# Output projection and expert-choice top-k merged into one stage of a hybrid layer, with the projection's weights loaded a stage earlier

### What is the reference?

```python
x  = x + gate1 * (concat(yf, yr) @ w_out)         # yf: Fourier half, yr: retention half
h2 = rmsnorm(x, norm2_g) * (1 + scale2) + shift2
aff = softmax(h2 @ w_router)                      # 16 experts
cap = 2 * t // 16                                 # 128 latent tokens, 32 context tokens
gates, idx = top_k(aff.T, cap)
xs = h2[idx]
y = ((silu(xs @ w_gate) * (xs @ w_up)) @ w_down) * gates    # per expert, 1024 x 2816
x = x + gate2 * scatter_add(y, idx)
```

### What was edited?

`w_out`, the router's weights and the retention half of the first two tiles are loaded while the Fourier stage runs, into buffers that both stages hold; the projection starts with the retention half. The router's product is taken from the rows ahead of the normalisation, with its weights scaled beforehand, and the factor and the shift are put in after it. Top-k moves into the same stage: the latent rows (48 partitions) are picked in 16 rounds that start after the eighth tile, with the two context tiles' work on VectorE between them, and the context rows get 4 rounds of their own on 16 partitions of 256 elements. The addition of `xt` moves from GpSimd to VectorE. The ring of expert weights is now first loaded in the expert stage, all of it but two loads behind the wait for the gather. The first expert's rows are turned through eight PSUM regions, with VectorE and ScalarE taking turns.

```diff
+        stack_o = ExitStack()
+        rawo = sb("rawo", [P, NK, D], F32, stack_o, side="right")
+        rawc = sb("rawc", [P, 2, NK, P], F32, stack_o, side="right")
+        wr = sb("wr", [P, NK, E], F32, stack_o, side="right")
+        yf = sb("yf", [P, N], F32, stack_o, side="right")
+        KO = [4, 5, 6, 7, 0, 1, 2, 3]
+        HALF = [slice(4, 8), slice(0, 4)]
+        d_raw = [sem(f"d_raw{i}") for i in range(NK)]
+        d_wr, d_early = sem("d_wr"), [sem("d_early0"), sem("d_early1")]
+        catv = catT.rearrange("(k p) n -> p k n", p=P)
...
+                        if first:
+                            for k in KO:
+                                sp.dma_start(rawo[:, k, :], io["w_out"][0, k * P:(k + 1) * P, :]).then_inc(d_raw[k], 16)
+                            for t in range(2):
+                                sp.dma_start(rawc[:, t, HALF[0], :], catv[:, HALF[0], t * P:(t + 1) * P]
+                                             ).then_inc(d_early[t], 16)
+                            sp.dma_start(wr[:], io["w_router"][0].rearrange("(k p) e -> p k e", p=P)).then_inc(d_wr, 16)
...
                     store(H - 1)
-                    sp.wait_ge(c_out, 16 + 16 * H)
...
                 def _(sp):
+                    sp.wait_ge(c_out, 16 + 16 * H)
+                    for t in range(2):
+                        sp.dma_start(rawc[:, t, HALF[1], :], catv[:, HALF[1], t * P:(t + 1) * P]).then_inc(d_cat[t], 16)
+                        sp.dma_start(xt[:, t, :], x_rows(t)).then_inc(d_x[t], 16)
+                    for t in range(T):
+                        if t + 2 < T:
+                            sp.wait_ge(d_clo, 2 * t + 2)
+                            sp.dma_start(rawc[:, t % 2, :, :], catv[:, :, (t + 2) * P:(t + 3) * P]).then_inc(d_cat[t % 2], 16)
+                        sp.wait_ge(d_x1, t + 1)
+                        sp.dma_start(acc[t * P:(t + 1) * P, :], x1[:, t % 2, :]).then_inc(d_st[t % 2], 16)
+                        if t + 2 < T:
+                            sp.dma_start(xt[:, t % 2, :], x_rows(t + 2)).then_inc(d_x[t % 2], 16)
+                        sp.wait_ge(d_xn, t + 1)
+                        sp.dma_start(xn2[t * P:(t + 1) * P, :], xn[:, t % 2, :]).then_inc(d_st[t % 2], 16)
                     for sm in d_st:
-                        sp.sem_inc(sm, 32)
-                    for k in range(NK):
-                        if k < 2:
-                            sp.dma_start(rawc[:, k, :, :], catv[:, :, k * P:(k + 1) * P]).then_inc(d_cat[k], 16)
-                        sp.dma_start(rawo[:, k, :], io["w_out"][0, k * P:(k + 1) * P, :]).then_inc(d_raw[k], 16)
-                    sp.dma_start(wr[:], io["w_router"][0].rearrange("(k p) e -> p k e", p=P)).then_inc(d_wr, 16)
-                    def step(n, slot):
-                        if inside(n, 0):
-                            if not isinstance(n, int) or n >= 2:
-                                sp.wait_ge(d_x1, n - 1)
-                            if isinstance(n, int) and n >= TS:
-                                src = io["x_prompt"][0, (n - TS) * P:(n - TS + 1) * P, :]
-                            else:
-                                src = io["x_sample"][0, bass.ds(n * P, P), :]
-                            sp.dma_start(xt[:, slot, :], src).then_inc(d_x[slot], 16)
-                        if inside(n, 2) and (not isinstance(n, int)):
-                            sp.wait_ge(d_clo, 2 + n + 1)
-                            sp.dma_start(rawc[:, slot, :, :], catv[:, :, bass.ds((n + 2) * P, P)]).then_inc(d_cat[slot], 16)
-                        elif inside(n, 2):
-                            sp.wait_ge(d_clo, 2 + n + 1)
-                            sp.dma_start(rawc[:, slot, :, :], catv[:, :, (n + 2) * P:(n + 3) * P]).then_inc(d_cat[slot], 16)
-                        if inside(n, -1):
-                            sp.wait_ge(d_xn, n)
-                            for dst, src in ((acc, x1), (xn2, xn)):
-                                sp.dma_start(dst[bass.ds((n - 1) * P, P), :], src[:, 1 - slot, :]).then_inc(d_st[1 - slot], 16)
-                    schedule(sp, step)
-                    for sm in d_st:
-                        sp.wait_ge(sm, 32 + 32 * T // 2)
+                        sp.wait_ge(sm, 32 * T // 2)
                 @block.tensor
...
+                    def shift_rows():
+                        pe.wait_ge(d_wr, 16)
+                        for r in range(2):
                             for k in range(NK):
-                                if isinstance(n, int) and n == 0:
-                                    pe.wait_ge(d_lo, k + 1)
-                                for half in range(2):
-                                    for a, b in ((0, 0), (0, 1), (1, 0)):
-                                        mm = pe.matmul(ops[slot][:, half * 512:(half + 1) * 512], ca[a][:, slot, k, :],
-                                                       wo[b][:, k, half * 512:(half + 1) * 512],
-                                                       start=(k == 0 and a == b), stop=(k == NK - 1 and a == 1))
-                                if isinstance(n, int) and n == 0 and k in (5, 7):
-                                    gate_rows(k // 6)
-                            mm.then_inc(d_mm, 1)
-                        if inside(n, -3):
-                            t = n - 3
-                            if isinstance(n, int) and t == 0:
-                                pe.wait_ge(d_wr, 16)
-                            pe.wait_ge(d_h2, 1 + t + 1)
-                            pe.wait_ge(d_lc, t + 1)
-                            for k in range(NK):
-                                mm = pe.matmul(lg[:, 0:E], h2T[:, 1 - slot, k, :], wr[:, k, :], start=(k == 0),
-                                               stop=(k == NK - 1))
-                            mm.then_inc(d_lg, 1)
-                        if inside(n, -2):
-                            t = n - 2
-                            pe.wait_ge(d_xn, t + 1)
-                            pe.wait_ge(d_h2, t + 1)
-                            if isinstance(n, int) and t == 0:
-                                pe.wait_ge(d_bcc, 2)
-                            for k in range(NK):
-                                mm = pe.transpose(trs[:, k * P:(k + 1) * P], xn[:, slot, k * P:(k + 1) * P], ident[:])
-                            mm.then_inc(d_tr, 1)
-                    schedule(pe, step)
+                                mm = pe.matmul(lg[:, r * E:(r + 1) * E], modT[:, 3, k, r:r + 1].broadcast_to([P, P]),
+                                               wr[:, k, :], start=(k == 0), stop=(k == NK - 1))
+                        mm.then_inc(d_sr, 1)
+                    def transposes(t):
+                        pe.wait_ge(d_x1, t + 1)
+                        if t == 0:
+                            pe.wait_ge(d_bcc, 2)
+                        for k in range(NK):
+                            mm = pe.transpose(trs[:, k * P:(k + 1) * P], x1[:, t % 2, k * P:(k + 1) * P], ident[:])
+                        mm.then_inc(d_tr, 1)
+                    def partials(t):
+                        pe.wait_ge(d_xT, t + 1)
+                        if t == 0:
+                            pe.wait_ge(d_src, 1)
+                            pe.wait_ge(d_tab, 1)
+                        else:
+                            pe.wait_ge(d_lc, t)
+                        for k in range(NK):
+                            j = k % 4
+                            mm = pe.matmul(lg[32 * j:32 * j + 32, 0:P], wrA[:, req(t), k, :], x1T[:, k, :],
+                                           start=(k < 4), stop=(k >= 4), skip_group_check=True)
+                        mm.then_inc(d_part, 1)
+                    def logits(t):
+                        pe.wait_ge(d_parts, t + 1)
+                        pe.matmul(lg[:, P:P + E], parts[:], fold4[:], start=True, stop=True).then_inc(d_lg, 1)
+                    for n in range(T):
+                        if n >= 2:
+                            pe.wait_ge(d_gx, n - 1)
+                        if n == 1:
+                            pe.wait_ge(d_bcc, 1)
+                        for kk, k in enumerate(KO):
+                            if kk % 4 == 0:
+                                pe.wait_ge(d_clo, 2 * n + kk // 4 + 1)
+                            if n == 0:
+                                pe.wait_ge(d_lo, kk + 1)
+                            for half in range(2):
+                                for a, b in ((0, 0), (0, 1), (1, 0)):
+                                    mm = pe.matmul(ops[n % 2][:, half * 512:(half + 1) * 512], ca[a][:, n % 2, k, :],
+                                                   wo[b][:, k, half * 512:(half + 1) * 512],
+                                                   start=(kk == 0 and a == b), stop=(kk == NK - 1 and a == 1))
+                            if n == 0 and kk in (5, 7):
+                                gate_rows(rows[kk // 6], kk // 6, 1 + kk // 6)
```

(244 more changed lines are left out.)

206 lines of the change are left out of this document (35 added, 171 removed).

### Where does the old version spend its time?

One profiled execution on the slowest core, in us unless ns is written; L12 is line 12 of the kernel. 1 busy time (PEld: TensorE's weight loads), 2 busy tenths in 40 slices (PEclk: granted clock), 3 DMA queues, 4 the chain that ended last, 5 costly groups with the idle time before them and its releaser, 6 DMA issues. The chain is left out here.

```text
span 3225.4 us, 50784 instructions
## 1 busy us (share of the span) xinstructions
PE 3049.0 (95%) x20599; PEld 2638.2 (82%) x20599; DVE 1034.3 (32%) x1959; ACT 692.2 (21%) x1150; POOL 347.1 (11%) x444
## 2 busy tenths in 40 slices
PE   8999998989399999999999999999999999999994
PEld 2699997668298888888888888888888888888883
DVE  1334332132533333333333233333323333333322
ACT  2222221133112111211122111222211121112212
POOL 1234332022100000000000000000000000000002
PEclk9899999989599999999999999999999999999997
DMA  8311102053566877869686876869687786968684
GB/s 320 125 37 31 37 25 66 31 179 132 176 206 214 294 231 259 264 204 303 207 285 225 274 254 220 290 201 299 214 294 230 261 262 205 302 206 288 214 278 145
DMA packets 483307, 668.27 MB, mean 207 GB/s; under 512 B 14689, under 2 KB 418993, under 8 KB 480050
## 3 DMA queue, kind: packets, MB, share of 16 engines
q1 hardware_dynamic: 476978, 644.45, 59.7%
q0 software_dynamic: 6144, 20.98, 2.8%
HBM read 633.39 MB, written 31.98 MB: 206 GB/s over the span
## 5 line engine op out<-in xcount | busy, mean ns | idle before, releaser
L1365 PEld LDWEIGHTS psG<-X,rawW 128*128 128x128 f32 x5632 | 772.5, 190 | 74.3 <-issue 73.4
L1365 PE MATMUL psG<-X,rawW 128*128 128x160 f32 x5632 | 814.8, 303 | 2.1 <-issue 1.3
L1365 PE MATMUL psU<-X,rawW 128*128 128x160 f32 x5632 | 793.7, 299 | 0.0
L1365 PEld LDWEIGHTS psU<-X,rawW 128*128 128x128 f32 x5632 | 774.5, 190 | 0.0
L1446 ACT ACTIVATE wD_hi<-rawW 128x1024 fp32r<-128x1024 f32 x352 | 353.1, 1050 | 1313.6 <-PE psP L1384 1286.1
L1493 DVE TENSOR_TENSOR wD_lo<-rawW,wD_hi 128x1024 fp32r<-128x1024 f32 x352 | 415.1, 1220 | 558.3 <-ACT wD_hi L1446 558.3
L1498 DVE TENSOR_TENSOR hf<-sg,psU 128x320 f32<-128x320 f32 x176 | 85.9, 488 | 940.8 <-issue 863.3
L1379 PE MATMUL psS<-wD_hi,hid_hi 128*128 128x512 f32 x704 | 240.2, 422 | 0.0
L1379 PE MATMUL psS<-wD_hi,hid_lo 128*128 128x512 f32 x704 | 220.9, 394 | 0.0
L1379 PE MATMUL psS<-wD_lo,hid_hi 128*128 128x512 f32 x704 | 218.0, 391 | 0.0
L1522 POOL DMA_INDIRECT xgS<-xn,gi x16 | 17.5, 1096 | 1758.2 <-DVE gi L1490 1721.9
(11 more groups left out here) (216 smaller groups left out, 2810.0 us busy)
## 6 DMA issues: line engine op xcount, KB each, us to landing
rawW<-in_w_gate SPq DMA_DIRECT2D x176, 1024.0 KB, 8.0
rawW<-in_w_up SPq DMA_DIRECT2D x176, 1024.0 KB, 11.1
rawW<-in_w_down SPq DMA_DIRECT2D x176, 1024.0 KB, 5.2
wm<-in_w_mod SPq DMA_DIRECT2D x24, 1024.0 KB, 5.0
raw<-in_w_in SPq DMA_DIRECT2D x32, 192.0 KB, 2.5
rawc<-catT SPq DMA_DIRECT2D x10, 512.0 KB, 5.8
acc<-x SPq DMA_DIRECT2D x10, 512.0 KB, 2.7
xn<-xn SPq DMA_DIRECT2D x10, 512.0 KB, 4.1
```

The source lines that it names most:

```text
L1365: mm = pe.matmul(out[:, f, 0:C], w[:, k, f * P:(f + 1) * P], X[:, odd, k, :], start=(k == 0), stop=(k == NK - 1), skip_group_check=True)
```

### How long did it take before?

| | before |
|---|---|
| median of 3 runs | 3227.38 us (3224.41 to 3227.96) |
| the profiled execution, and its span | 3227.47 us, span 3225.4 us |
| PE matmul busy | 3049.0 us (95%) |
| DVE busy | 1034.3 us (32%) |
| ACT busy | 692.2 us (21%) |
| POOL busy | 347.1 us (11%) |
| data moved | 668.27 MB, mean 207 GB/s |

### What was predicted before the run?

TensorE (95% busy) bounds the kernel except from about 797 to 886 us, where router tail, top-k, gather and X do. Indices 22 us plus 1 us from X against the gather give 23 us: 3204 us, 8 in 10 between 3192 and 3217.

### Faster or slower?

The kernel after takes 3192.75 us (median of 4 runs, 3190.36 to 3198.23) against 3225.89 us of the kernel before in the same comparison: a ratio of 0.99, 95% interval 0.9883 to 0.9917, or 33.1 us less. The profiled executions span 3193.2 and 3225.4 us, 32.2 us apart.

A forecast was written before the change was run, and what follows sets the result against it.

The forecast's parts named there:

- The start's gain is spent within the projection: Projection: first matmul about 7 us earlier, lost again before the tenth tile ends, its matmuls still ending near 797 us.
- The indices 22 us earlier: Top-k behind the projection: six of sixteen rounds move beside the context tiles, indices ready at about 846 instead of 868 us.
- X (the first expert's rows, turned) 4 to 5 us shorter, the gather 3 to 4 us longer: Expert start: X 7 instead of 12 us through eight banks; gather perhaps 3 to 4 us more, sharing its queue with weight loads.
- The rival, that the weights can't be caught up: Expert weights: 12 MB not caught up at 207 GB/s, costing about 30 us, ending near 3234 us; chance of slower 0.03.
- What follows the first expert product of the same length: Expert stage: 2339 us over 176 steps of 13.3 us, no lasting stall expected and no gain there in the sum.

### Why was the prediction right, and the term that it left out?

The time fell by 33.1 us where 23 were forecast (3204 us, measured 3192.75). That is 0.75 us inside the range of 3192 to 3217, and two of the four executions lay below it: the range held, but the sum lacked a term. The path from the last projection product to the first expert product is the main cause: it took 89.7 us before (796.7 to 886.4) and takes 62.5 us after (798.7 to 861.2). As the projection ended 2.0 us later, 25.2 us of this reach the end.

- **The start's gain is spent within the projection: right.** The first product came 7.8 us earlier, and the last one still ended at 798.7 us, against the 797 forecast. The forecast gave two reasons, the shift rows (the shift times the router's weights, about 4 us) and a pace of 13 to 14 us a tile as before. The shift rows took 3.64 us. The pace was a little lower, 12.85 us from tile to tile against 13.52 before. The router product on 32 columns takes 0.65 us a tile, and 0.29 more to add up its four parts, where the full-width one took 1.85. The Trainium skill's page "TensorEngine Tiling (Array Packing)", section Key Properties, says that different tiles can load weights and multiply in parallel; the trace agrees, with four passes that start within 0.02 us of each other and 16 passes of 128 columns in 0.65 us, against 1.95 us for 16 passes of the same width over the whole array in the gate rows. What the forecast did not have is the first tile's wait of 2.45 us for the split of the second tile's rows, and the clock. The clock granted to TensorE was 0.54 of full speed from 674 to 677.7 us and 0.53 from 681 to 684.6, though TensorE had been busy without a pause from 661 to 674, 3.6 us of it on the 16-column passes of the shift rows; in the trace of the same kernel with its SBUF tiles shifted it was 1.00 in all these stretches, and the last product ended at 796.0 us. So the 798.7 itself varies: in four traces with the same projection code the last product ended between 796.0 and 799.3 us. The early loads are not worthless for all that: with the loads of `w_out`, of the router's weights and of the first tiles' retention half put back into the merged stage, the gather started 7.8 us later. They pay for work that would otherwise have lengthened the stage.
- **The indices 22 us earlier: right, 23.2 measured.** Two things carry it. With all sixteen rounds put behind the last tile, the gather started 7.7 us later. And the tail of the projection is short: in that same kernel 8.3 us lie between reading the last product and the first maximum, where before it was 31.5, because the router work of three tiles was left at the end, 8.5 us from one to the next. Leaving two of these three out of the kernel before moved the first maximum by 13.9 us. Part of this second gain is given back: the context rows' own rounds took 5.8 us (5 forecast), and the router work moved into the projection.
- **X (the first expert's rows, turned) 4 to 5 us shorter, the gather 3 to 4 us longer: right, 5.5 and 3.6.** With one PSUM bank and VectorE alone put back, first turn to first product went from 6.0 to 11.5 us. The gather took 8.8 us beside two loads of 1 MB, 5.2 without them. In all eight traces its first part landed 7.5 to 7.8 us after its issue where the two loads were in flight, and 4.4 to 4.5 where they were not. That the loads are the reason is likely; no run held them back, so it is not shown.
- **The rival, that the weights can't be caught up: it did not happen.** The queue moved 371 GB/s where the rival counted on 207, and TensorE was busy for all of the 20 us from 875 to 895 us. The first expert took 157.5 us to its scatter, against 158.6 before. Here the mean rate over the span was what the kernel asked for, not what the queue could do. The step of 13.3 us in the rival's price was wrong as well: 2339 us over 176 steps counts the 46.6 us behind the last expert product too, and a step took 13.03 us (143.36 over 11).
- **What follows the first expert product of the same length: wrong, and this is the missing term.** The sum moved the start of the experts and held the 2339 us behind it fixed. They came to 2331.9 us. Of the 7.1 us, 4.8 come from where the ring of expert weights and the tiles behind it lie in SBUF: the change lets the logits go before the experts, which shifts the ring by 256 bytes and the rest by 640. Shifting them back in the kernel after made an expert 143.24 instead of 142.94 us; shifting them in the kernel before made it 143.06 instead of 143.36. Another 1.8 us are the edges of the loop over the experts, six of which cost 0.2 to 0.44 us more before. They don't depend on these places, and in the kernel before with two tiles' router work left out, which has the old places, they were gone too. All kernels have the same loop, so the code ahead of it, hence where its instructions lie, is the likely cause; that is argued and not shown.

TensorE's clock can account for the 0.5 us that is left. In the kernel after it was granted 0.50, 1.2 GHz, from 845 to 865 us, after a stretch in which TensorE had little to do (9.6 us busy of the 53 from 797 to 850), and 1.00, 2.4 GHz, from 866 us on. The Trainium skill's page "TensorE: Matmul & The Clock Gate", Part 1, says that throttled is the default state and that activity releases it; the trace agrees at this place, here and before (0.50 from 870 to 892 us, 1.00 from 893). So the experts began at the lower clock for about 4 us after and about 6 before; at half speed this difference is worth up to 1 us, an estimate from these stretches.

### What carries over to other kernels?

Count what is left behind the last product of a stage, not only what the stage costs per tile: three pipelined tails, 8.5 us apart, were the largest piece here. They ran at half clock (granted 0.50): one router product took 3.57 us there and 1.85 right behind the last projection product.

```profile
811.16 3.57 PE L1052 MATMUL lg<-wr,h2T 128*128 128x16 f32 x16 [3.16 <-ACT L L1107]
```

Independent work of an idle engine (the latent rounds) belongs beside the last tiles. When a load is moved ahead, ask whether it shortens the stage or pays for added work, and test it by putting it back. For a stage that runs for 70% of the time with 176 equal steps, allow 0.3% either way for unchanged code: a few hundred bytes of shift in SBUF were worth 4.8 us here, and longer loop edges, likely from other code ahead of the loop, 1.8 us.

### What did the runs show that was not expected?

- A shift of SBUF addresses by 256 to 640 bytes changed the mean of a 128x512 product (the down projection) from 422 to 419 ns and an expert by 0.30 us, in both directions and in two kernels. Which of the moved tiles does it is open.
- The step over the same loop edge on TensorE took 0.31 to 0.37 us in six of the eight traces, and up to 0.75 us in two, the kernel before and its copy with the new places.
- GpSimd's sixteen diagonal tiles took 12.5 us before and 17.3 us after, while VectorE was splitting weights beside them; with the loads of `w_out` late and VectorE waiting, the same work took 9.5 us. That VectorE's work is the cause is not shown.
